# An eight-core decoder layer in fp32: the low-rank gate product from x as loaded, in four column groups of the array

### What does this kernel compute?

```python
xn  = rmsnorm(x, norm1_g)                       # x * rsqrt(mean(x*x) + eps) * g, 1024 channels
z   = xn @ w_in                                 # rg_x, rg_y, q, k, v, g_lr (16 columns), ...
xc  = causal_conv4(rg_x)                        # then the RG-LRU gates and its recurrence
zg  = g_lr @ gla_w_gate + gla_b_gate            # the low-rank product g_lr, widened to 512
log_alpha = log_sigmoid(zg) / 16                # GLA's decay, used to weight the keys k
```

### What does the change do?

The low-rank product no longer reads `x_hi` and `x_lo` with split weights (48 matmuls of 348 columns). GpSimd multiplies the 16 weight columns by g once, and TensorE multiplies plain fp32 weights by x as loaded, in four groups of 32 array columns: each takes 262 of the columns of x, in two halves of 131, so 64 matmul calls in 16 batches of four. They accumulate in the unused ends of two PSUM banks and wait for no Ln; the wait for the first evacuation moves to channel block 2. VectorE scales the result in five pieces instead of three, and its order changes: `rg_lo(2)` ahead of the first evacuation, `low_rank` ahead of the first two taps, `conv(1)` behind the log gate, `wk_lo(2)`, `wk_lo(3)` and `rg_lo(3)` behind `evacuate(2)`. ScalarE's order is changed to match (`rg_hi(2)`, `conv_start(1)`). In two late loops an add of squares stands ahead of a wait instead of behind it.

```diff
 FILL = (5, 3)
+LQ = 262
+LQ_AT = (0, LQ, 2 * LQ, T - LQ)
 SUM_COLS = (slice(0, 512), slice(512, 1024), slice(1024, T))
...
         glo = at("gla_low_rank_own", top[0], L, F32R, parts=GR)
-        low = new("low_rank_split", 2 * RANK * KB, F32R)
+        low = new("low_rank_weighted", 2 * RANK * KB)
         assert L <= 2 * RANK * KB
...
         own_x = hd(XN, KB)[:, :, L_O:L_E]
-        low_out = [b[0:2 * RANK, 0:NW] for b in (b7, b6, banks[:, 0])]
+        low_out = banks[:, 3:5, NW:NW + LQ // 2]
...
             gate_weights_load(0)
+            nc.gpsimd.memset(low, 0.0).then_inc(low_ready, 1)
+            pool.wait_ge(*loaded(U_LOW))
+            pool.wait_ge(g1_loaded, 16)
+            pool.wait_ge(low_ready, 1)
+            nc.gpsimd.tensor_tensor(hd(low, KB)[:, :, 0:RANK], hd(raw[SLOT[U_LOW]][:, 0:KB * RANK], KB),
+                                    prm[:, 0:KB].unsqueeze(2).broadcast_to([P, KB, RANK]), ALU.mult)\
+                .then_inc(unit_done[SLOT[U_LOW]], 1)
             pool.dma_start(O["rg_old"], I["rg_old"]).then_inc(stored, 16)
...
                         pe.wait_ge(xl_done, (3, 1, 2)[n])
-                    if j == 2 and k == 0 and n == 0:
-
-                        pe.wait_ge(glr_done, 3)
+                    if j == 2 and k == 0 and n == 1:
+
+                        pe.wait_ge(ext_done, 1)
                     c = slice(k * T + n * NW, k * T + (n + 1) * NW)
...
+
+            def low_rank():
+
+                pe.wait_ge(*done(U_LOW))
+                for k in range(KB):
+                    for i in range(2):
+                        for n in range(4):
+                            c = LQ_AT[n] + i * LQ // 2
+                            ins = mm(low_out[32 * n:32 * n + 32, i], blk(low, k, 2 * RANK), xr[k][:, c:c + LQ // 2],
+                                     start=False, stop=k == KB - 1, tile_position=(0, 32 * n), skip_group_check=True)
+                    ins.then_inc(low_mm, 1)
...
                 rg_main(1, k)
-            def low_rank(n, k):
-
-                c, o = slice(k * T + n * NW, k * T + (n + 1) * NW), low_out[n]
-                mm(o, blk(low, k, 2 * RANK), XH[:, c], start=k == 0, stop=False)
-                ins = mm(o, blk(low, k, 2 * RANK), XL[:, c], start=False, stop=k == KB - 1)
-                if k == KB - 1:
-                    ins.then_inc(low_mm, 1)
-            pe.wait_ge(*done(U_LOW))
             pe.wait_ge(sum_done, KB)
...
-            pe.wait_ge(ln_done, 2)
-            for k in range(KB):
-                low_rank(0, k)
-            pe.wait_ge(ln_done, 3)
-            for k in range(KB):
-                low_rank(1, k)
-
-            pe.wait_ge(ext_done, 1)
-            for k in range(KB):
-                low_rank(2, k)
+            low_rank()
...
-                pe.wait_ge(glr_done, 3)
+                pe.wait_ge(ln_done, 3)
                 pe.wait_ge(r_done, 1)
...
                         token_sums()
-                    if k == (4 if j == 2 else 1):
+                    if k == (3 if j == 2 else 1):
                         zg(j - 2)
...
                     tail_part(1)
-                if k == 3:
-                    act.wait_ge(*loaded(U_LOW))
-                    a(hd(low, KB)[:, :, 0:RANK], hd(raw[SLOT[U_LOW]][:, 0:KB * RANK], KB), ACT.Copy).then_inc(low_hi, 1)
             def wk_hi_part(i):
...
             wk_hi_part(1)
+            rg_hi(2)
             act.wait_ge(set_v, 1)
...
             a(rbc, rbc, ACT.Exp, scale=-0.5).then_inc(r_done, 1)
-            rg_hi(2)
...
                 act.wait_ge(ext_done, 2 * j + 2)
+                if j < 2:
+                    act.wait_ge(low_mm, j + 2)
                 if j >= 2:
...
             wk_hi_part(2)
-            act.wait_ge(glr_done, 3)
+            act.wait_ge(glr_done, 5)
             for r in (0, 4 * RANK):
             wk_hi_part(NWK - 1)
-            conv_start(1)
             rg_hi(3)
...
             log_gates(0)
+            conv_start(1)
...
                     v.tensor_tensor(rbc, rbc, sq[k % 2], ALU.add).then_inc(sum_done, 1)
-                if k == 3:
-                    dve.wait_ge(low_hi, 1)
-                    l3, r3 = hd(low, KB), hd(raw[SLOT[U_LOW]][:, 0:KB * RANK], KB)
-                    v.tensor_tensor(l3[:, :, RANK:2 * RANK], r3, l3[:, :, 0:RANK].bitcast(F32), ALU.subtract).then_inc(unit_done[SLOT[U_LOW]], 1)
...
-
+            rg_lo(2)
+
+            dve.wait_ge(low_mm, 1)
             dve.wait_ge(xl_done, KB + 2)
...
-                dve.wait_ge(low_mm, 2)
-                for n in range(2):
-                    c = slice(n * NW, (n + 1) * NW)
-                    v.tensor_tensor(glr_raw[:, c], low_out[n], rbc[0:2 * RANK, c], ALU.mult).then_inc(glr_done, 1)
-                dve.wait_ge(low_mm, 3)
-                c = slice(2 * NW, T)
-                v.tensor_tensor(glr_raw[:, c], low_out[2], rbc[0:2 * RANK, c], ALU.mult).then_inc(glr_done, 1)
+                dve.wait_ge(low_mm, KB)
+                half = LQ // 2
+                for n, c in enumerate(LQ_AT[:3]):
+                    r = slice(32 * n, 32 * n + 32)
+                    v.tensor_tensor(hd(glr_raw[:, c:c + LQ], 2), low_out[r], hd(rbc[r, c:c + LQ], 2), ALU.mult).then_inc(glr_done, 1)
+                for i in range(2):
+                    c = max(LQ_AT[3] + i * half, 3 * LQ)
+                    o = c - LQ_AT[3] - i * half
+                    v.tensor_tensor(glr_raw[:, c:c + half - o], low_out[96:128, i, o:half], rbc[96:128, c:c + half - o], ALU.mult)\
+                        .then_inc(glr_done, 1)
...
             evacuate(0)
-            rg_lo(2)
+            low_rank()
             conv(0, (0, 1))
-            low_rank()
+            token_factors()
+            low_rank_lo()
             conv(0, (2,))
             evacuate(1)
-            token_factors()
-            low_rank_lo()
-            wk_lo(2)
-            conv(1)
-
...
             log_gates_split(0)
-            wk_lo(3)
-            rg_lo(3)
+            conv(1)
...
             evacuate(2)
+            wk_lo(2)
+            wk_lo(3)
+            rg_lo(3)
             rg_lo(4)
...
                 u = U_OUT + j
+                if j >= 2:
+                    add_square(j - 1, 0, W)
                 dve.wait_ge(*done(u))
...
                 v.tensor_scalar(blk(XN2, j, W), blk(X2, j, W), par("g2", j), None, ALU.mult).then_inc(xn2_done, 1)
-                if j >= 2:
-                    add_square(j - 1, 0, W)
             add_square(KB - 1, 0, W)
...
             for m in range(KB):
+                if m >= 2:
+                    add_square(m - 1, KB, ON)
                 dve.wait_ge(*done(U_OF_DN[m, TH - 1]))
...
                 v.tensor_scalar(blk(YG, m, ON), blk(Y, m, ON), par("gf", m), None, ALU.mult).then_inc(yg_done, 1)
-                if 2 <= m < KB:
-                    add_square(m - 1, KB, ON)
             dve.wait_ge(r_done, 4)
```

More of the change, by code:

```diff
@@ L295, in build @@
         set_v, set_a, der_done = sem("set_v"), sem("set_a"), sem("der_done")
-        rgw_hi, low_hi, wk_hi, xh_done, xl_done = (sem(n) for n in (
-            "rgw_hi", "low_hi", "wk_hi", "xh_done", "xl_done"))
+        rgw_hi, low_ready, wk_hi, xh_done, xl_done = (sem(n) for n in (
+            "rgw_hi", "low_ready", "wk_hi", "xh_done", "xl_done"))
         sq_done, sum_done, sum_mm, ln_done, r_done = (sem(n) for n in ("sq_done", "sum_done", "sum_mm", "ln_done", "r_done"))
```

### Where does the old version spend its time?

One profiled execution on the slowest core, in us unless ns is written; L12 is line 12 of the kernel. 1 busy time (PEld: TensorE's weight loads), 2 busy tenths in 40 slices (PEclk: granted clock), 3 DMA queues, 4 the chain that ended last, 5 costly groups with the idle time before them and its releaser, 6 DMA issues.

```text
span 533.8 us, 10536 instructions; the slowest of 8 cores (529.3 to 533.8 us)
## 1 busy us (share of the span) xinstructions
PE 515.7 (97%) x3615; PEld 469.9 (88%) x3615; DVE 278.6 (52%) x547; ACT 268.3 (50%) x436; POOL 36.9 (7%) x51
## 2 busy tenths in 40 slices
PE   7999999999999999999999999999999999999995
PEld 6988798898897787888767999999999999999995
DVE  4879666877867869492324423011245555552112
ACT  4865489888798899732124213000135555553000
POOL 0286100000000111000000000000000000000000
PEclk9999999999999999999999999999999999999999
DMA  7934401011010596322344439899999999999892
GB/s 205 321 126 126 138 24 46 2 45 45 1 52 6 151 316 238 103 59 80 102 139 154 167 137 252 285 284 285 297 297 281 297 292 294 289 262 298 294 283 79
DMA packets 27236, 95.38 MB, mean 179 GB/s; under 512 B 3352, under 2 KB 4184, under 8 KB 27184
## 3 DMA queue, kind: packets, MB, share of 16 engines
q1 hardware_dynamic: 24480, 86.41, 52.3%
q0 software_dynamic: 2272, 7.43, 4.6%
q10 hardware_dynamic: 432, 0.87, 0.5%
HBM read 93.02 MB, written 1.71 MB: 177 GB/s over the span
## 4 chain that ended last, share of the span: by engine, by line
PE 70%; DVE 8%; ACT 7%; DMA 7%; issue 6%; DVEq 0%; ACTq 0%; SPq 0%
PE banks L707 38%; PE banks L507 7%; PE banks L509 7%; PE banks L508 7%; DMA w_raw<-in_w 6%; PE banks L829 3%; DVE rg_xc L1375 2%; DVE rg_mult L1500 2%; PE banks L530 1%; DMA x_raw<-in_x 1%; ACT rg_r L1066 1%; PE banks L852 1%; ACT rg_xc L1013 1%; DVE rg_i_b L1493 1%; DVE rg_mult L1470 1%
## 5 line engine op out<-in xcount | busy, mean ns | idle before, releaser
L707 PE MATMUL banks<-xn,w_raw 128*128 128x131 f32 x768 | 87.3, 275 | 0.9 <-DMA w_raw<-in_w 0.9
L707 PEld LDWEIGHTS banks<-xn,w_raw 128*128 128x128 f32 x768 | 86.9, 189 | 1.2 <-issue 1.1
L707 PE MATMUL banks<-xn_own,w_raw 128*128 128x131 f32 (+1 forms) x640 | 81.9, 279 | 1.0 <-DMA w_raw<-in_w 0.6
L707 PEld LDWEIGHTS banks<-xn_own,w_raw 128*128 128x128 f32 x640 | 77.6, 190 | 4.9 <-issue 3.7
L507 PE MATMUL banks<-x_hi,w_hi 128*128 128x348 f32 x192 | 63.3, 330 | 2.1 <-DVE x_lo L1324 2.1
L508 PE MATMUL banks<-x_lo,w_hi 128*128 128x348 f32 x192 | 62.7, 327 | 0.0
L509 PE MATMUL banks<-x_hi,w_lo 128*128 128x348 f32 x192 | 62.6, 326 | 0.0
L707 PE MATMUL banks<-ffn_act,w_raw 128*128 128x129 f32 x384 | 43.5, 275 | 0.5 <-DMA w_raw<-in_w 0.5
L707 PEld LDWEIGHTS banks<-ffn_act,w_raw 128*128 128x128 f32 x384 | 43.1, 191 | 0.8 <-issue 0.8
L507 PEld LDWEIGHTS banks<-x_hi,w_hi 128*128 128x128 f32 x192 | 36.8, 192 | 4.2 <-issue 3.5
L1375 DVE SCALAR_TENSOR_TENSOR rg_xc<-rg_ext,params,rg_xc 128x1044 f32<-128x1044 f32 x24 | 31.3, 1305 | 15.5 <-ACT rg_xc L1013 13.9
(11 more groups left out here) (295 smaller groups left out, 924.6 us busy)
## 6 DMA issues: line engine op xcount, KB each, us to landing
w_raw<-in_w SPq DMA_DIRECT2D x154, 512.0 KB, 5.8
x_raw<-in_x SPq DMA_DIRECT2D x7, 522.0 KB, 11.1
x_tokens<-in_x_tokens POOLq DMA_DIRECT2D x7, 512.0 KB, 7.0
w_raw<-in_w SPq DMA_DIRECT2D x2, 384.0 KB, 8.6
xn_own<-in_x_own ACTq DMA_DIRECT2D x1, 592.0 KB, 3.6
x_own<-in_x_own POOLq DMA_DIRECT2D x1, 592.0 KB, 3.9
x_raw<-in_x SPq DMA_DIRECT2D x3, 174.0 KB, 4.5
rg_gate_weights<-in_rg_gates POOLq DMA_DIRECT2D x8, 64.0 KB, 2.1
```

The lines of the kernel that those rows point to most:

```text
L707: ins = mm(out, blk(raw[s], k, P), rhs(k), start=first and k == 0, stop=last and k == KB - 1)
```

### How fast was the old version?

| what | value |
|---|---|
| time, median of 3 runs | 536.21 us (536.18 to 536.27) |
| the profiled execution: its own time / span of its slowest core | 535.33 / 533.8 us |
| busy share of the span: TensorE, VectorE, ScalarE, GpSimd | 97%, 52%, 50%, 7% |
| granted TensorE clock, each of 40 slices | 0.9 or more |
| chain that ended last: TensorE, VectorE, ScalarE, DMA, issue | 70%, 8%, 7%, 7%, 6% |
| last Ln and the Exp of the norm factor | Exp from 37.77, 1.08 us |
| first evacuation of channel block 0 (needs the Exp) | from 39.02, 1.25 us |
| log gate 0: widening matmul / VectorE's first operation after it | from 54.21 / from 56.76 us |
| TensorE from 64 to 84 us | busy 20.00 of 20.00 us |
| last add of squares ahead of the final norm / its sum matmul | from 527.52, 0.29 us / from 527.96 us |

### Faster or slower?

New time over old: 1.0055, so slower.

The changed kernel takes 538.94 us (median), against 536.19 us for the kernel before on the same chip: a ratio of 1.0055, 95% interval 1.0034 to 1.0077, so about 2.9 us slower. One execution in six of each kernel ran in a slower state of the chip (558.01 and 564.73 us); the medians include it, the ratio does not. The profiled execution took 538.98 us, with a span of 537.1 us on its slowest core, 4.

A forecast was written before the change was run, and what follows sets the result against it. The prediction took TensorE to bound this stage, its next wait being VectorE's: 536.2 + 1.3 (later key product) + 1.7 (clock) - 0.3 (end) = 538.9 us, range 536.3 to 540.6.

The forecast's parts named there:

- the start of the key product: Behind channel block 2: VectorE ends the key weights' last low part at 61.3 us instead of 59.99, start 1.3 us later.
- The length of the low-rank product: On TensorE: 4.5 us, from 37.0 to 41.5 us, instead of 7.7, so TensorE gains 3.9 us.
- The clock: TensorE's granted clock falls behind a wait of over 6 us, slowing the key product's first half; 1.7 us counted.
- the statement that the clock stayed at 1.00 in the kernel before: In the kernel before, TensorE never idled as long as over 6 us, and its granted clock stayed at 1.00.
- The end: At the kernel's end: the earlier add of squares saves about 0.3 us.
- The sum: Whole kernel: 536.2 + 1.3 + 1.7 - 0.3 = 538.9 us.
- The way to the other side: Low-rank product ends before first evacuation (40.3 us), VectorE's list starts 1.2 us sooner, clock holds: 536.0 us; faster 0.07, same 0.18.

### Why the kernel became slower, and where the prediction stood

The main cause: the first key product, behind channel block 2, waits for VectorE to end the last two low parts of the split key weights. The new order puts both behind the taps of block 1 and the evacuation of block 2; before, both stood ahead of that evacuation, and one ahead of the taps too. TensorE saves 3.9 us in the low-rank product and some more in waits ahead of it and behind it (0.49 us for the Ln and 0.25 us for a log gate before, none now), arrives 4.8 us earlier, and then waits 6.66 us; the key product starts 1.1 us later than before (26.63 against 25.50 us behind the channel sums, the matmuls with ones from which stages are counted here). The granted clock, halved during this wait, makes the first half of the key product last 4.78 us instead of 2.94. With the two splits moved ahead of those taps, the key product started 5.8 us earlier than in the changed kernel. With the wait filled by unused matmuls the 1.84 us of clock came back and the kernel took 1.0025 of before instead of 1.0055. With the splits moved and the wait that this left filled, it took 0.9962.

- **VectorE, not TensorE, sets the start of the key product.** The prediction let it start 1.3 us later than before, because two taps and an evacuation (4.0 us) now stand inside VectorE's list between the scaling of the low-rank product and the last split. That held: 1.1 us later. With the product changed alone and the order of VectorE and ScalarE kept, the key product started 25.61 us behind the sums, as before (25.50): TensorE's gain was lost to VectorE either way, and the new order added the delay.
- **The length of the low-rank product was mis-sized.** The prediction took 4.5 us, a choice below the 5.2 us that it scaled from a batch of 256 columns standing alone between other matmuls (0.64 us). It took 3.74 us: 128 matmuls at 29 ns each. One fp32 matmul of 131 columns over the whole array costs 112 ns (1.79 us for 16 in the kernel before), so the four groups ran 3.8 times as fast. The Trainium skill, "TensorEngine Tiling (Array Packing)", Key Properties, says that different tiles load weights and multiply in parallel; the trace agrees, with these 29 ns. The error cost the sum little, because VectorE began 0.4 us earlier (41.09 instead of 41.5) but needed 0.3 us more than summed (20.1 us instead of 19.8).
- **The clock.** The prediction expected the granted clock to fall to its lower level behind a wait of over 6 us, and counted 1.7 us. It fell on all eight cores during the wait, from 1.00 to 0.50, that is to 1.2 GHz, and cost 1.3 to 2.4 us by core, 1.84 us on average. The Trainium skill, "TensorE: Matmul & The Clock Gate", Part 1, has two levels, 1.2 and 2.4 GHz, by recent activity; the trace agrees, with 0.50 late in the wait and in the first matmuls behind it, and 1.00 before and after. That the clock would fall was reasoned; that it would cost 1.7 us was not worked out (half speed throughout would have cost 3 us), so the nearness of this term is luck. And the statement that the clock stayed at 1.00 in the kernel before holds for the core that was read, and for all cores in this stage, but not for all cores of the whole kernel: on cores 0 and 7 it was as low as 0.54 and 0.50 from 10 to 15 us, and on cores 0, 3 and 7 it fell again for a few us near 203 us, behind waits of only 0.4 and 0.7 to 0.9 us.
- **The end.** An add of squares ahead of a wait instead of behind it was to save 0.3 us; from the last addition to the norm's Ln the trace of the slowest core shows 1.46 us instead of 1.82, 0.36 us less.
- **The sum.** 1.1 + 1.8 - 0.4 = 2.5 us, with 2.9 us measured (1.8 to 4.1 by the interval). That the predicted time is within 0.1 us of the median, 538.94 us, is luck: the interval is far wider, and the terms above do not add up to all of the 2.9 us. What lies between is within the spread of the later stages, which in either kernel take up to 4 us more on one core than on another; no run took it apart.
- **The way to the other side,** a product that ends ahead of the first evacuation and leaves the clock high, did not come about: the product ended at 40.96 us, the evacuation at 40.52, and the wait of 6.66 us was there all the same.

What the experiments add is that the better order alone brings back the time of before and no more. With the key weights' splits moved ahead, the gates started 1.8 us earlier than before, but behind a wait of 2.79 us the clock fell on seven of eight cores and took about 1.6 us back there; the time stayed that of before (0.9999). That the clock would hold through this shorter wait was expected and was wrong. Only with that wait filled by unused matmuls did the kernel gain (0.9962).

### What carries over to other kernels?

When an engine that is always busy gets a shorter piece of work, walk the list of the engine that it waits for next, in its new order, up to the operation that releases it; the gain ends there. Operations that release the bottleneck belong ahead of operations that release work further down: two splits of 1.2 us, put behind 5.8 us of taps and an evacuation, held the key product back by 5.8 us, more than the 4.8 us by which TensorE came earlier. And a gain that turns into idle time of TensorE can cost more than it saved, as its clock can fall (1.84 us here, behind 6.66 us of idling): see what fills the wait before counting the gain.

### What was not expected of the hardware?

Shorter waits than the one forecast were followed by half the granted clock, and not on every core. With the key weights' splits moved ahead, a wait of 2.8 us, with one of 0.85 us some 3 us ahead of it, did so on seven of eight cores and left the eighth at 1.00; about 1.6 us or nothing for the same wait. With the product changed alone, a wait of 2.3 to 2.4 us brought the clock down on five cores; on the other three it fell only at the next two waits, of 1.0 and 0.6 us. Where it fell and later work still had to wait for another engine, it cost nothing: four of those five cores started the gates as early as before. Still shorter waits precede a fall in the kernel before. TensorE of core 0 there, and its stretches (us of the span, then length, busy time and matmuls, granted clock, DMA share, GB/s):

```profile
196.70 2.25 PE L707 MATMUL banks<-xn_own,w_raw 128*128 128x148 f32 x16 [0.40 <-ACT gla_q L1048]
...
200.06 1.99 PE L530 MATMUL banks<-rg_xc,rg_gate_weights 64*128 64x348 f32 x6 [0.70 <-ACT rg_r L1066]
201.98 3.95 PE L707 MATMUL banks<-xn_own,w_raw 128*128 128x148 f32 x16
```

```profile
200.00:202.00 2.00, 1.94 (x7) 1.00 0.91 281
202.00:204.00 2.00, 2.00 (x10) 0.60 1.00 360
204.00:206.00 2.00, 2.00 (x9) 0.55 0.75 305
```

Cores 3 and 7 show the same (0.71 and 0.86 us for the second wait); the other five cores have waits of 0.4 us and 0.7 to 0.9 us there too and stay at 1.00. So from 0.4 to 2.8 us the length of a wait does not tell by itself, in these traces, whether the clock falls; behind the 6.66 us it fell on every core.

The four column groups came close to four times the rate of the whole array on this shape, loads of the weights included: 29 ns a matmul of 131 columns against 112 ns. The Trainium skill, "TensorE: Matmul & The Clock Gate", Part 3, describes several matmuls running at once in the tiles of the array; the trace agrees, with this ratio of 3.8.
